# Sums of squares for the norms of K and Q: ScalarE accumulates them per 64 columns in the first two chunks

## The chip, the cores and the metric

The kernel runs on the 8 cores of one Trainium2 chip. Each core takes one sequence of the batch (4096 tokens of 1024 numbers) through the whole block, with no exchange between cores. A core has engines that run their own instruction streams and meet only at semaphores: TensorE (PE in the profile) multiplies, VectorE (DVE), ScalarE (ACT) and GpSimd (POOL) work element by element, and SyncE (SP) issues transfers. The metric is the device time of the slowest core in microseconds (us). The kernel before takes 2292.44 us (median of 3 runs, 2291.04 to 2293.73).

## The reference

For one core the reference is, in short:

```python
h = _rmsnorm(x, g_mix)
z = h @ w_in                                  # b, c, v, q, k, va, two gates
y_c = (b * causal_conv3(c * v)) @ w_conv_out
q = rope(_rmsnorm(q.reshape(S, 4, 2, 64), q_norm))   # per 64 columns
k = rope(_rmsnorm(k.reshape(S, 4, 2, 64), k_norm))
p = softmax(chunk_causal(q k^T / 8))          # one map for each half of a head
y_a = (rmsnorm_per_head((p[0] - lam * p[1]) @ va) * 0.8) @ w_attn_out
x = x + (sigmoid(gc) * y_c + sigmoid(ga) * y_a) @ w_o
x = x + (silu(h2 @ w_g) * (h2 @ w_u)) @ w_down       # h2 = _rmsnorm(x, g_ffn)
```

The change concerns the norm of K and Q. A row of 512 projected numbers falls into 8 groups of 64, and each group needs the sum of its 64 squares before it can be scaled.

## The kernel before, in words

The 4096 tokens are worked off in 8 chunks of 512 (`T`), j = 0 to 7. For a chunk, 4 tiles of 128 tokens are normalised and transposed (`N`), then projected to K, V and Q (`K`, `V`, `Q`; 8 matmuls of 512 columns into one PSUM bank for each tile), the convolution's inputs come out transposed (`CV`, 12 banks), and after them gates, attention, output projection, and the feed-forward part.

One list, `whole_order()`, holds the steps of the whole program as (kind, chunk, tile), and every engine walks through this same list and emits its own part of each step. Chunk 0 is laid out in `chunk_first()`, the main part of a later chunk in `chunk_main(j)`; `weave()` puts the attention of the chunk before (steps `S`, `P`, `OE`, `OH`, `ON`, `TO`) between the projections of the next one. So the order on each engine is fixed, and an engine that waits holds up all that stands behind it.

Dense results rotate through three PSUM banks. A step that opens a bank waits on PE until the last reader of the bank's former content has signalled (`bank_freed`). For K and Q that is semaphore `z`, raised by the third VectorE instruction of the step.

A K or Q step (64 of them, 8 per chunk; n is its number) goes so:

- PE: 8 matmuls (L736) into a bank.
- ACT: one Square of the bank, 128x512, into one of two halves of `scrQ` (L867), signal `zs`. It waits for the matmuls, and for `rq` of the step two before, as `scrQ` has two halves.
- DVE: waits for `zs` (L1091 and the wait ahead of it), multiplies the bank by the cosine table (L1091), and the swapped halves by the sine table (L1094, L1096, which raises `z` and so frees the bank); sums the squares of `scrQ` per 64 columns into `ss8` (L1098, signal `rq`); adds the two products (L1102).
- Once per four tiles (`RK`, `RQ`), DVE turns the 32 sums into inverse roots with 8 small instructions (L949 to L965); then `YK`/`YQ` scale each tile (L1116), PE transposes it (`TK`/`TQ`, L744), and ACT copies it out (L875).

Other names in the rows below: L880 is ACT's copy of V, L886 its copy of a convolution input, L927 the exponential of the scores, L935 the copy of an attention result (`OE`), L939 the squares with an accumulator over such a result (`OH`), L826 the transposes of the normalised result (`TO`), L818 the matmuls with the probabilities (`P`), L801 the scores (`S`), L750 the convolution inputs and gates, L1165 DVE's add of the output projection to x.

The Square is this line:

```python
nc.scalar.activation(out=scrQ[:, n % 2, :], in_=bank(*key)[:], func=AF.Square).then_inc(sm["zs"], 1)
```

Of the kernel before, what the change touches and what calls it, by code (L numbers as in the profile page):

```python
# [11 lines left out]
AF = mybir.ActivationFunctionType  # L12
ALU = mybir.AluOpType
AX = mybir.AxisListType
# [5 lines left out]
NST = S // T  # L20
# [422 lines left out]
def build_program():  # L443
    nc = bass.Bass("TRN2", target_bir_lowering=False, dynamic_dma_scratch_size=4096)
# [12 lines left out]
    with contextlib.ExitStack() as es:  # L457

        def sb(name, shape, dt):
            return es.enter_context(nc.sbuf_tensor(name, shape, dt))  # L460

        sm = {n: es.enter_context(nc.semaphore("s_" + n)) for n in SEMS}
# [28 lines left out]
        ss8 = sb("ss8", [128, 2, 3, 32], F32)  # L491
# [7 lines left out]
        scrQ = scrM[:, 1:3, :]  # L499
# [20 lines left out]
        def x1(j):  # L520
            return x1_last if j == NST - 1 else x1_big
# [9 lines left out]
        def bank(*key):  # L531
            return banks[tb.bank[key][0]]

        def bank_bf(*key):
            return bank(*key)[:].bitcast(BF16)
# [26 lines left out]
        def heads(n):  # L562

            return 16 * min(n, 8) + 8 * max(n - 8, 0)
# [264 lines left out]
        def act_program():  # L829
            ac = Once(nc.scalar, sm)  # L830
# [5 lines left out]
            for kind, j, i in tb.order:  # L836
                key = (kind, j, i)
# [8 lines left out]
                elif kind == "NS":  # L846
# [3 lines left out]
                    else:  # L850
                        ac.wait_ge("sqx", 4 * j + i)
                        if j == 1 and i == 0:
                            ac.wait_ge("xn", 4)
                    nc.scalar.activation(out=x_junk(j, i), in_=x_tile(j, i), func=AF.Square,
                                         accum_out=small[:, SM_SS + i:SM_SS + i + 1]).then_inc(sm["sqx"], 1)
# [6 lines left out]
                elif kind in ("K", "Q"):  # L862
                    n = 8 * j + i + (4 if kind == "Q" else 0)
                    ac.wait_ge("pe_d", done)
                    ac.wait_ge("rq", n - 1)
                    ac.wait_ge("bg", NFC * (j - 1))
                    nc.scalar.activation(out=scrQ[:, n % 2, :], in_=bank(*key)[:], func=AF.Square).then_inc(sm["zs"], 1)  # L867
                elif kind in ("TK", "TQ"):
                    bv = bank_bf(*key)[:, 0:512].rearrange("p (c k) -> p c k", c=4)
                    c0 = j * T + i * 128  # L870
# [5 lines left out]
                elif kind == "V":  # L876
                    ac.wait_ge("pe_d", done)
                    if j == 2:
                        ac.wait_ge("ms", 16 * len(MAIN))
                    nc.scalar.copy(out=Vs[:, j * 4 + i, :, 0:128], in_=bank(*key)[:].rearrange("p (h d) -> p h d", h=4)).then_inc(sm["v"], 1)  # L880
                elif kind == "CV" and CONV_SEQ[i][0] == "c":
                    c4 = 4 * j + CONV_SEQ[i][1]
                    ac.wait_ge("pe_d", done)
                    ac.wait_ge("mx", 8 * j)
                    ac.wait_ge("cv", 7 * (c4 - 1) + 6)
                    nc.scalar.copy(out=scrU[:, 0, 2:T + 2], in_=bank(*key)[:]).then_inc(sm["cu"], 1)  # L886
                elif kind == "GC":
                    ac.wait_ge("pe_d", done)
                    ac.wait_ge("cv", 7 * (4 * j + 4))
                    ac.wait_ge("mx", 8 * j + i - 1)  # L890
                    nc.scalar.activation(out=scrU[:, i % 2, 0:T], in_=bank(*key)[:], func=AF.Tanh, bias=hb[:, i:i + 1],
                                         scale=0.5).then_inc(sm["tg"], 1)
                elif kind == "GA":
                    ac.wait_ge("pe_d", done)
                    if i >= 3:
                        ac.wait_ge("am", 8 * j + i - 2)
                    else:
                        ac.wait_ge("rq", 8 * min(j + 2, NST))
                        ac.wait_ge("bg", NFC * j)
                    nc.scalar.activation(out=scrM[:, i % 3, :], in_=bank(*key)[:], func=AF.Tanh, bias=hb[:, 8 + i:9 + i],  # L900
                                         scale=0.5).then_inc(sm["ta"], 1)
                elif kind == "WO":
                    tile = 0 if i == 0 else 1 + i % 2
                    ac.wait_ge("x1", 8 * j + i + 1)
                    if i >= 3:
                        ac.wait_ge("xa", 7 * j + i - 2)
                    nc.scalar.activation(out=scrM[:, tile, :], in_=x1(j)[:, i, :], func=AF.Square).then_inc(sm["xsq"], 1)  # L907
                elif kind == "XR":
                    ac.wait_ge("pe_d", done)
                    ac.wait_ge("y", 8 * min(j + 1, NST - 1) + 8)  # L910
                    nc.scalar.copy(out=h2r, in_=bank(*key)[:]).then_inc(sm["rb"], 1)
                elif kind == "G":
                    ac.wait_ge("pe_d", done)
                    if i == 0:
                        ac.wait_ge("pe_d", G["XS", j, 0] + 1)
                    if i >= 3:
                        ac.wait_ge("bg", NFC * j + i - 2)
                    else:
                        ac.wait_ge("xa", 7 * (j + 1))
                    nc.scalar.activation(out=scrM[:, i % 3, :], in_=bank(*key)[:], func=AF.Tanh, scale=0.5).then_inc(sm["tf"], 1)  # L920
                elif kind == "S":
                    for k in (i, i + 1):
                        u, kts, is_first, is_last = tb.part[k]
                        w = 128 * len(kts)
                        ac.wait_ge("pe_s", k + 1)
                        ac.wait_ge("pe_p", k - 3)
                        nc.scalar.activation(out=Pb[:, k % 4, :, 0:w], in_=sc[k % 2][:, :, 0:w], func=AF.Exp,  # L927
                                             scale=0.125).then_inc(sm["ex"], 1)
                        if is_last:
                            ac.wait_ge("ex", k + 1)  # L930
                            nc.scalar.copy(out=Pb[64:128, k % 4, :, w - 128:w - 64], in_=zer[64:128]).then_inc(sm["mk"], 1)
                elif kind == "OE":
                    ac.wait_ge("pe_p", tb.first_part[j] + (i + 1) * (j + 1))
                    ac.wait_ge("oc", heads(4 * j + i // 4))
                    nc.scalar.copy(out=oS[:, i % 4], in_=ob[:, 0:258].rearrange("p (n d) -> p n d", n=2)).then_inc(sm["oe"], 1)  # L935
                elif kind == "OH":
                    for c in range(4):
                        ac.wait_ge("oc", heads(4 * j + i) + 4 + c)
                        nc.scalar.activation(out=oS[:, c, 1, 0:128], in_=oS[:, c, 0, 0:128], func=AF.Square,  # L939
                                             scale=128 ** -0.5, accum_out=nrm[:, 1, 0, 4 + c:5 + c]).then_inc(sm["osq"], 1)  # L940

        def dve_program():
            ve = Once(nc.vector, sm)
# [77 lines left out]
            for kind, j, i in tb.order:  # L1021
                key = (kind, j, i)
# [25 lines left out]
                elif kind == "N":  # L1048
                    ve.wait_ge("pe_d", done)
                    nc.vector.tensor_tensor(  # L1050
                        out=h1[:, j % 2, :, i * 128:(i + 1) * 128], in0=bank_bf(*key).rearrange("p (c k) -> p c k", c=8),
                        in1=cst[:, C_GMIX:C_GMIX + 8].unsqueeze(2).to_broadcast([128, 8, 128]), op=ALU.mult).then_inc(sm["h1"], 1)
                elif kind == "TB":
# [19 lines left out]
                    for qk, c0 in ((1, C_KN), (0, C_QN)):  # L1073
                        for kd in range(2):
                            g = (cst[:, c0:c0 + 64] if kd == 0 else gsw[:, qk, :]).rearrange("p (h d) -> p h d", h=2)
                            for hf in range(2):
                                nc.vector.tensor_tensor(
                                    out=tabs[:, 2 * qk + kd, :, hf * 32:(hf + 1) * 32],
                                    in0=csj[:, kd, :, :] if j >= 2 else trg[:, j, kd],
                                    in1=g[:, hf, :].unsqueeze(1).to_broadcast([128, 4, 32]), op=ALU.mult).then_inc(sm["tb"], 1)  # L1080
                elif kind in ("K", "Q"):
                    q = kind == "Q"
                    n = 8 * j + i + 4 * q
# [8 lines left out]
                                            op=ALU.mult).then_inc(sm["ro"], 1)  # L1092
# [2 lines left out]
                                            in1=t1[:, 0:32].unsqueeze(1).to_broadcast([128, 8, 32]), op=ALU.mult).then_inc(sm["ro"], 1)  # L1095
                    nc.vector.tensor_tensor(out=r3[:, :, 32:64], in0=b3[:, :, 0:32],  # L1096
                                            in1=t1[:, 32:64].unsqueeze(1).to_broadcast([128, 8, 32]), op=ALU.mult).then_inc(sm["z"], 1)
                    nc.vector.tensor_reduce(out=ss8[:, q, 0, 8 * i:8 * i + 8], in_=scrQ[:, n % 2, :].rearrange("p (g d) -> p g d", g=8),  # L1098
                                            axis=AX.X, op=ALU.add).then_inc(sm["rq"], 1)
                    ve.wait_ge("ro", 3 * n + 2)  # L1100
                    ve.wait_ge("z", n + 1)
                    nc.vector.tensor_tensor(out=z, in0=z, in1=rot[:], op=ALU.add).then_inc(sm["ro"], 1)  # L1102
                elif kind in ("RK", "RQ"):
                    q = kind == "RQ"
                    n0 = 8 * (2 * j + q)
                    ve.wait_ge("rq", n0 // 2 + 4)
                    rsqrt("rk", n0, ss8[:, q, 0, :], 1.0 / 64, ss8[:, q, 1, :], ss8[:, q, 2, :], ss8[:, q, 0, :])
                elif kind in ("YK", "YQ"):
                    q = kind == "YQ"
                    n = 8 * j + i + 4 * q  # L1110
                    ve.wait_ge("rk", 8 * (2 * j + q + 1))
                    ve.wait_ge("ro", 3 * (n + 1))
                    if n >= 2:
# [3 lines left out]
                        out=yq[:, n % 2, :].rearrange("p (g d) -> p g d", g=8),  # L1117
                        in0=scrZ[:, n % 4, :].rearrange("p (g d) -> p g d", g=8),
                        in1=ss8[:, q, 2, 8 * i:8 * i + 8].unsqueeze(2).to_broadcast([128, 8, 64]), op=ALU.mult).then_inc(sm["y"], 1)
                elif kind == "CV":  # L1120
# [7 lines left out]
                    elif what == "v":  # L1128
# [7 lines left out]
                        for dlt in (1, 0):  # L1136
                            ve.wait_ge("cv", b0 + 5 - dlt)
                            nc.vector.scalar_tensor_tensor(
                                out=y[:, 0:T], in0=u[:, dlt:T + dlt], scalar=cst[:, cw + dlt:cw + dlt + 1], in1=y[:, 0:T],
# [18 lines left out]
                elif kind == "WO":  # L1158
                    n = tb.xuse["W", j, i]
# [11 lines left out]
                elif kind == "H2":  # L1171
                    ve.wait_ge("rb", j + 1)
                    nc.vector.scalar_tensor_tensor(
                        out=h2[:, i, :], in0=x1(j)[:, i, :], scalar=cst[:, C_GFFN + i:C_GFFN + i + 1], in1=h2r,
# [12 lines left out]
                elif kind == "D2":  # L1187
                    n = tb.xuse["D", j, i]
# [18 lines left out]
                elif kind == "ON":  # L1207
# [7 lines left out]
                    if hh >= 1:  # L1215
                        ve.wait_ge("pe_d", G["TO", j - (i == 0), (i - 1) % 4] + 1)
                    nc.vector.tensor_tensor(out=onq[:], in0=oS[:, :, 0, 0:128], in1=nrm[:, 1, 1, 0:4].unsqueeze(2).to_broadcast([128, 4, 128]),
                                            op=ALU.mult).then_inc(sm["oc"], 1)
# [76 lines left out]
```

## Time and profile before

| | |
|---|---|
| median of 3 runs | 2292.44 us |
| profiled execution, slowest core's time | 2292.59 us |
| span of the profiled core (core 5), first to last instruction | 2291.5 us |
| spans of all cores | 2277.2 to 2291.5 us |
| mean granted TensorE clock, per core | 0.986 to 0.990 |
| PE busy | 2195.4 us, 96% |
| DVE busy | 1013.2 us, 44% |
| ACT busy | 1044.5 us, 46% |
| POOL busy | 210.6 us, 9% |

The span is 1.1 us shorter than the execution's own time. PE is busy for nearly the whole span, so the time can change by what keeps PE waiting, and by PE's own speed: PE runs at one of two clock levels, 2.4 GHz (1.00 in the profile's column) or 1.2 GHz (0.50), and a stretch in between shows a mean. An average over the span does not tell what happens in chunks 0 and 1, which take up the first 190 us; the stretches have to be looked at one by one.

### The profile page before, as it was taken

The page shows a single profiled execution, that of the slowest core. Times are in us where ns is not written, and L with a number is a line of the kernel's source. Part 1 is how long each engine was busy: PE and PEld are TensorE (multiplying, and loading weights), DVE is VectorE, ACT ScalarE, POOL GpSimd, SP SyncE. Part 2 cuts the span into 40 slices and gives each one's busy share as a digit, 9 for nine tenths or more (in the row PEclk, how much of TensorE's full clock was granted, in tenths as well). Part 3 has the DMA queues.
Part 4 walks back from the last instruction along what each step waited for, and adds up shares of the span by engine and source line. Part 5 has one row for each costly group of instructions (what it writes and reads, how often), then busy time and mean ns, then how long its engine had stood idle before and what let it go on. Part 6 is the DMA issues. An engine that isn't in the chain of part 4 may idle for free.

```text
span 2291.5 us, 48065 instructions; the slowest of 8 cores (2277.2 to 2291.5 us)
## 1 busy us (share of the span) xinstructions
PE 2195.4 (96%) x17024; PEld 1151.5 (50%) x17024; DVE 1013.2 (44%) x2069; ACT 1044.5 (46%) x1761; POOL 210.6 (9%) x620
## 2 busy tenths in 40 slices
PE   5879899899999999999999999999999999999899
PEld 2434444345554555555555555555555556555344
DVE  6665444544445434444345343443434343222342
ACT  3453343145433554345543555535665446664110
POOL 1001220011100210011100111001010001000100
PEclk9989899999999999999999999999999999999999
DMA  9664997768675643564345543455333454224644
GB/s 189 156 219 101 212 212 177 217 212 198 175 224 186 201 138 130 175 206 135 133 135 172 185 135 125 132 169 186 124 119 105 143 171 139 84 84 146 223 156 152
DMA packets 120841, 371.16 MB, mean 162 GB/s; under 512 B 13344, under 2 KB 14240, under 8 KB 120480
## 3 DMA queue, kind: packets, MB, share of 16 engines
q1 hardware_dynamic: 109264, 327.70, 44.2%
q0 software_dynamic: 11344, 40.38, 11.0%
q8 instruction: 143, 2.34, 0.4%
q14 instruction: 90, 0.74, 0.1%
HBM read 341.81 MB, written 66.58 MB: 178 GB/s over the span
## 4 chain that ended last, share of the span: by engine, by line
PE 85%; DMA 6%; DVE 3%; issue 3%; ACT 2%; SPq 1%; DVEq 0%; ACTq 0%; POOL 0%; POOLq 0%
PE bank L783 25%; PE bank L750 16%; PE bank L790 12%; PE ob L818 11%; PE sc L801 6%; PE bank L736 6%; PE bank L767 4%; PE bank L761 2%; PE bank L755 2%; DMA wsc<-wS 1%; DMA xr<-xT 1%; DMA out<-xr 1%; DMA wS<-wsc 1%; DMA big<-x 1%; ACT Pb L927 1%
## 5 line engine op out<-in xcount | busy, mean ns | idle before, releaser
L783 PE MATMUL bank<-h,wS 128*128 128x512 bf16 x2816 | 647.2, 379 | 4.8 <-DVE scrM L1178 3.0
L927 ACT ACTIVATE Pb<-sc 128x768 bf16<-128x768 f32 (+3 forms) x576 | 519.5, 950 | 192.0 <-PE sc L801 191.0
L783 PEld LDWEIGHTS bank<-h,wS 128*128 128x128 bf16 x2816 | 265.4, 98 | 282.4 <-issue 6.3
L750 PE MATMUL bank<-h,wS 128*128 128x512 bf16 x1600 | 379.1, 384 | 11.0 <-DMA wS<-wsc 8.4
L818 PE MATMUL ob<-Vs,Pb 128*128 128x129 bf16 x4224 | 332.9, 221 | 8.4 <-ACT oS L935 8.1
L790 PE MATMUL bank<-big,wS 128*128 128x512 bf16 x1408 | 326.9, 381 | 2.5 <-DVE kT L1165 1.6
L818 PEld LDWEIGHTS ob<-Vs,Pb 128*128 128x128 bf16 x4224 | 260.7, 98 | 103.8 <-issue 17.8
L1178 DVE SCALAR_TENSOR_TENSOR scrM<-scrM,bank 128x512 f32<-128x512 f32 x176 | 121.0, 688 | 353.6 <-ACT scrM L920 353.5
L750 PEld LDWEIGHTS bank<-h,wS 128*128 128x128 bf16 x1600 | 152.6, 99 | 194.0 <-issue 32.1
L920 ACT ACTIVATE scrM<-bank 128x512 f32<-128x512 f32 x176 | 104.8, 595 | 255.8 <-PE bank L783 255.5
L790 PEld LDWEIGHTS bank<-big,wS 128*128 128x128 bf16 x1408 | 133.7, 98 | 145.4 <-issue 7.8
L1186 DVE TENSOR_TENSOR big<-bank,scrM 128x512 bf16<-128x512 f32 x176 | 121.7, 692 | 147.1 <-PE bank L783 143.6
L801 PEld LDWEIGHTS sc<-qT,kT 64*128 64x128 bf16 x4224 | 119.1, 94 | 119.5 <-issue 115.7
L801 PE MATMUL sc<-qT,kT 64*128 64x128 bf16 x4224 | 169.6, 217 | 8.2 <-ACT Pb L927 5.0
L1191 DVE SCALAR_TENSOR_TENSOR xr<-bank,xr 128x512 f32<-128x512 f32 x64 | 44.2, 691 | 214.4 <-PE bank L790 213.6
L736 PE MATMUL bank<-wS,h 128*128 128x512 bf16 x576 | 135.0, 381 | 0.5 <-DMA wS<-wsc 0.5
L767 PE MATMUL bank<-mixT,wS 128*128 128x512 bf16 x512 | 120.5, 385 | 4.5 <-DVE mixT L1157 2.5
L900 ACT ACTIVATE scrM<-bank,small 128x512 f32<-128x512 f32 x64 | 44.0, 687 | 166.0 <-PE bank L750 160.1
L695 POOL TENSOR_TENSOR scrM<-scrM 128x512 f32<-128x512 f32 x56 | 71.0, 1268 | 417.3 <-ACT scrM L907 416.8
L1165 DVE SCALAR_TENSOR_TENSOR big<-bank,xr 128x512 f32<-128x512 f32 x56 | 38.7, 692 | 130.4 <-PE bank L767 89.2
L1091 DVE TENSOR_TENSOR scrZ<-bank,tabs 128x512 f32<-128x512 f32 x64 | 44.2, 691 | 108.2 <-ACT scrM L867 107.7
L935 ACT COPY oS<-ob 128x258 f32<-128x258 f32 x128 | 48.0, 375 | 88.9 <-PE ob L818 88.5
(147 smaller groups left out, 1772.5 us busy)
## 6 DMA issues: line engine op xcount, KB each, us to landing
wS<-wsc SPq DMA_DIRECT2D x400, 512.0 KB, 4.0
wS<-wblk POOLq DMA_DIRECT2D x65, 512.0 KB, 9.6
wsc<-wS SPq DMA_DIRECT2D x49, 512.0 KB, 8.7
xr<-xT SPq DMA_DIRECT2D x64, 256.0 KB, 5.2
xr<-x1s SPq DMA_DIRECT2D x64, 256.0 KB, 3.8
out<-xr SPq DMA_DIRECT2D x64, 256.0 KB, 3.6
x1s<-big SPq DMA_DIRECT2D x56, 256.0 KB, 5.0
xs<-x SPq DMA_DIRECT2D x26, 512.0 KB, 5.0
```

The source lines that it names most:

```text
L695: nc.gpsimd.tensor_tensor(out=scrM[:, 0, :], in0=scrM[:, 0, :], in1=scrM[:, 1 + i % 2, :], op=ALU.add).then_inc(sm["xa"], 1)
L736: ins = nc.tensor.matmul(bank(*key)[:], lhsT=h1[:, j % 2, k, i * 128:(i + 1) * 128], rhs=w512(b0 + k // 4, j, k % 4), start=(k == 0), stop ...
L750: ins = nc.tensor.matmul(bank(*key)[:], lhsT=w_(hf, j, o + k), rhs=h1[:, j % 2, k, :], start=(k == 0), stop=(k == 7))
L767: ins = nc.tensor.matmul(bank(*key)[:], lhsT=w_(H_WO + i // 2, j, (i % 2) * 8 + k), rhs=mixT[:, k, :], start=(k == 0), stop=(k == 7))
L783: ins = nc.tensor.matmul(bank(*key)[:], lhsT=w_(H_GU + i, j, o + k), rhs=h2[:, k, :], start=(k == 0), stop=(k == 7))
L790: ins = nc.tensor.matmul(bank("D", j, i)[:], lhsT=w_(H_DN + m // 16, turn(kind, j, i), m % 16), rhs=big[:, k, :], start=(k == 0), stop=(k ...
L801: ins = nc.tensor.matmul(sc[k % 2][:, n, m * 128:(m + 1) * 128], lhsT=kT[n * 64:(n + 1) * 64, h, kt * 128:(kt + 1) * 128], rhs=qT[n * 64:( ...
L818: ins = nc.tensor.matmul(ob[:, n * 129:(n + 1) * 129], lhsT=Pb[:, i % 4, n, m * 128:(m + 1) * 128], rhs=Vs[:, kt, h, 0:129], start=(is_fir ...
L920: nc.scalar.activation(out=scrM[:, i % 3, :], in_=bank(*key)[:], func=AF.Tanh, scale=0.5).then_inc(sm["tf"], 1)
L927: nc.scalar.activation(out=Pb[:, k % 4, :, 0:w], in_=sc[k % 2][:, :, 0:w], func=AF.Exp, scale=0.125).then_inc(sm["ex"], 1)
L1178: nc.vector.scalar_tensor_tensor(out=scrM[:, i % 3, :], in0=scrM[:, i % 3, :], scalar=1.0, in1=bank(*key)[:], op0=ALU.add, op1=ALU.mult).t ...
L1186: nc.vector.tensor_tensor(out=big[:, i, :], in0=bank(*key)[:], in1=scrM[:, i % 3, :], op=ALU.mult).then_inc(sm["bg"], 1)
```

## The change

In chunks 0 and 1 (16 of the 64 K and Q steps) the one Square of 512 columns is replaced by 8 Squares of 64 columns, each of which also sums its results into one column of `ss8` (`accum_out`). The signal `zs` comes with the last of them. The 16 sums of DVE (L1098) are left out. The roots of these chunks wait for `zs` in place of `rq`, and the counts of `rq` are lower by 16 everywhere.

```diff
                     ac.wait_ge("pe_d", done)
-                    ac.wait_ge("rq", n - 1)
+                    ac.wait_ge("rq", n - 17)
                     ac.wait_ge("bg", NFC * (j - 1))
-                    nc.scalar.activation(out=scrQ[:, n % 2, :], in_=bank(*key)[:], func=AF.Square).then_inc(sm["zs"], 1)
+                    if j <= 1:
+                        for g in range(8):
+                            ins = nc.scalar.activation(out=scrQ[:, n % 2, g * 64:(g + 1) * 64], in_=bank(*key)[:, g * 64:(g + 1) * 64], func=AF.Square,
+                                                       accum_out=ss8[:, n // 4 % 2, 0, 8 * i + g:8 * i + g + 1])
+                        ins.then_inc(sm["zs"], 1)
+                    else:
+                        nc.scalar.activation(out=scrQ[:, n % 2, :], in_=bank(*key)[:], func=AF.Square).then_inc(sm["zs"], 1)
...
-                        ac.wait_ge("rq", 8 * min(j + 2, NST))
+                        ac.wait_ge("rq", 8 * min(j + 2, NST) - 16)
...
-                    nc.vector.tensor_reduce(out=ss8[:, q, 0, 8 * i:8 * i + 8], in_=scrQ[:, n % 2, :].rearrange("p (g d) -> p g d", g=8),
-                                            axis=AX.X, op=ALU.add).then_inc(sm["rq"], 1)
+                    if j >= 2:
+                        nc.vector.tensor_reduce(out=ss8[:, q, 0, 8 * i:8 * i + 8], in_=scrQ[:, n % 2, :].rearrange("p (g d) -> p g d", g=8),
+                                                axis=AX.X, op=ALU.add).then_inc(sm["rq"], 1)
...
-                    ve.wait_ge("rq", n0 // 2 + 4)
+                    ve.wait_ge(*(("zs", n0 // 2 + 4) if j <= 1 else ("rq", n0 // 2 - 12)))
```

ScalarE in chunk 1, from the Square of tile K1 to that of tile K2. `Pb` holds the probabilities of the attention of chunk 0, `oS` its results. Before:

```order
L867 ACTIVATE scrM<-bank 128x512 [waits s_pe_d,s_rq]
L927 ACTIVATE Pb<-sc 128x2x128 [waits s_pe_s]
L931 COPY Pb<-zer 64x2x64 [waits s_ex]
L927 ACTIVATE Pb<-sc 128x2x256 [waits s_pe_s]
L931 COPY Pb<-zer 64x2x64 [waits s_ex]
L935 COPY oS<-ob 128x258 [waits s_pe_p]
L880 CAST Vs<-bank 128x4x128 [waits s_pe_d]
L935 COPY oS<-ob 128x258 [waits s_pe_p]
L867 ACTIVATE scrM<-bank 128x512 [waits s_pe_d,s_rq]
```

The same stretch of ScalarE after the change (its lines from L867 on are 2 to 6 higher):

```order
L869 ACTIVATE scrM,ss<-bank 128x64 [waits s_pe_d]
L869 ACTIVATE scrM,ss<-bank 128x64 x7
L933 ACTIVATE Pb<-sc 128x2x128 [waits s_pe_s]
L937 COPY Pb<-zer 64x2x64 [waits s_ex]
L933 ACTIVATE Pb<-sc 128x2x256 [waits s_pe_s]
L937 COPY Pb<-zer 64x2x64 [waits s_ex]
L941 COPY oS<-ob 128x258 [waits s_pe_p]
L886 CAST Vs<-bank 128x4x128 [waits s_pe_d]
L941 COPY oS<-ob 128x258 [waits s_pe_p]
L869 ACTIVATE scrM,ss<-bank 128x64 [waits s_pe_d]
L869 ACTIVATE scrM,ss<-bank 128x64 x7
```

Nothing changed places: eight Squares stand where one stood, ahead of the exponentials and of the copy of `ob`, and they no longer wait for VectorE.

VectorE in chunk 0, tiles Q2 and Q3 with the scaling of tile K3 (L1116) between them. Before:

```order
L1091 TENSOR_TENSOR scrZ<-bank,tabs 128x512 [waits s_zs,s_y]
L1094 TENSOR_TENSOR rot<-bank,tabs 128x8x32 [waits s_ro]
L1096 TENSOR_TENSOR rot<-bank,tabs 128x8x32
L1098 TENSOR_REDUCE ss<-scrM 128x8
L1102 TENSOR_TENSOR scrZ<-scrZ,rot 128x512 [waits s_ro,s_z]
L1116 TENSOR_TENSOR yq<-scrZ,ss 128x512 [waits s_pe_d]
L1091 TENSOR_TENSOR scrZ<-bank,tabs 128x512 [waits s_zs,s_y]
```

The same stretch of VectorE after the change (lines 6 or 7 higher):

```order
L1097 TENSOR_TENSOR scrZ<-bank,tabs 128x512 [waits s_zs,s_y]
L1100 TENSOR_TENSOR rot<-bank,tabs 128x8x32 [waits s_ro]
L1102 TENSOR_TENSOR rot<-bank,tabs 128x8x32
L1109 TENSOR_TENSOR scrZ<-scrZ,rot 128x512 [waits s_ro,s_z]
L1123 TENSOR_TENSOR yq<-scrZ,ss 128x512 [waits s_pe_d]
L1097 TENSOR_TENSOR scrZ<-bank,tabs 128x512 [waits s_zs,s_y]
```

The sum is gone from behind the instruction that frees the bank; the first product still waits for `zs`.

## Rows read from the trace of the kernel before

**Rows 1.** Windows: start:end, length, busy us (instructions) of PE, PEld, DVE, ACT, POOL; clock

```profile
17.00:59.20 42.20, 31.00 (x137) 12.92 (x138) 29.90 (x72) 13.26 (x22) 0.00 (x0) 0.88 1.04 188
116.60:183.20 66.60, 51.75 (x301) 23.93 (x299) 47.11 (x131) 30.26 (x75) 0.00 (x0) 0.89 0.57 183
190.00:216.00 26.00, 25.59 (x138) 11.69 (x137) 15.54 (x25) 9.18 (x15) 2.12 (x4) 1.00 0.62 114
```

**Rows 2.** Timeline, chunk 0: start us, us, engine, line, op, out<-in [idle <-releaser]

```profile
41.25 0.17 DVE L949 TENSOR_SCALAR ss<-ss 128x32 f32<-128x32 f32 x1
...
47.83 0.60 ACT L867 ACTIVATE scrM<-bank 128x512 f32<-128x512 f32 x1 [2.34 <-PE bank L736]
...
53.27 0.69 DVE L1091 TENSOR_TENSOR scrZ<-bank,tabs 128x512 f32<-128x512 f32 x1 [1.16 <-ACT scrM L867]
...
54.54 0.68 DVE L1098 TENSOR_REDUCE ss<-scrM 128x8 f32<-128x512 f32 x1
...
54.77 1.89 PE L736 MATMUL bank<-kT,h 128*128 128x512 bf16 x8 [0.41 <-DVE rot L1096]
55.14 0.68 DVE L1102 TENSOR_TENSOR scrZ<-scrZ,rot 128x512 f32<-128x512 f32 x1
...
59.19 3.61 PE L750 MATMUL bank<-h,Vs 128*128 128x512 bf16 x16 [0.51 <-DVE rot L1096]
```

**Rows 3.** Timeline, chunk 1, tiles K1 to K3

```profile
125.47 1.28 ACT L927 ACT_TABLE_LOAD   x1
...
129.18 0.61 PE L818 MATMUL ob<-Vs,Pb 128*128 128x129 bf16 x8 [2.03 <-ACT oS L935]
...
131.67 0.60 ACT L867 ACTIVATE scrM<-bank 128x512 f32<-128x512 f32 x1 [1.41 <-PE bank L736]
...
140.80 0.38 PE L826 MATMUL bank<-ident,onq 128*128 128x128 bf16 x4 [3.38 <-DVE onq L1217]
141.01 0.60 ACT L867 ACTIVATE scrM<-bank 128x512 f32<-128x512 f32 x1
...
143.28 5.90 PE L750 MATMUL bank<-h,Vs 128*128 128x512 bf16 x16 [1.33 <-DVE rot L1096]
```

**Rows 4.** Timeline, chunk 1, tiles Q1 to Q3

```profile
166.35 0.60 ACT L867 ACTIVATE scrM<-bank 128x512 f32<-128x512 f32 x1 [5.75 <-PE bank L744]
...
168.62 1.89 PE L736 MATMUL bank<-kT,h 128*128 128x512 bf16 x8 [0.20 <-DVE rot L1096]
...
172.93 1.89 PE L736 MATMUL bank<-kT,h 128*128 128x512 bf16 x8
...
176.26 0.57 ACT L867 ACTIVATE scrM<-bank 128x512 f32<-128x512 f32 x1
...
182.46 0.59 PE L826 MATMUL bank<-ident,onq 128*128 128x128 bf16 x4 [4.19 <-DVE onq L1217]
```

**Rows 5.** ScalarE's groups by form: xcount, busy us, mean ns, idle before

```profile
L927 ACT ACTIVATE Pb<-sc 128x1024 bf16<-128x1024 f32 x400 | 394.6, 1021 | 111.3 <-PE sc L801 110.8
...
L867 ACT ACTIVATE scrM<-bank 128x512 f32<-128x512 f32 x64 | 38.2, 596 | 92.0 <-PE bank L736 83.0 <-PE bank L744 8.7
L939 ACT ACTIVATE oS<-oS 128x128 f32<-128x128 f32 x128 | 38.0, 299 | 68.5 <-DVE oS L1205 68.2
...
L939 ACT ACTIVATION_READ_ACCUMULATOR oS<-oS 128x1 f32 x128 | 23.9, 187 | 0.0
```

**Rows 6.** Timeline of ScalarE: one Square between two accumulator reads

```profile
111.39 0.19 ACT L939 ACTIVATION_READ_ACCUMULATOR oS<-oS 128x1 f32 x1
111.48 0.29 ACT L939 ACTIVATE oS<-oS 128x128 f32<-128x128 f32 x1
111.69 0.19 ACT L939 ACTIVATION_READ_ACCUMULATOR oS<-oS 128x1 f32 x1
```

**Rows 7.** Timeline, a wait for a transfer behind chunk 1

```profile
224.89 1.10 SPq L630 DMA_DIRECT2D xr<-xT  x1
...
231.49 0.69 DVE L1165 SCALAR_TENSOR_TENSOR big<-bank,xr 128x512 f32<-128x512 f32 x1 [6.33 <-DMA xr<-xT]
```

## The prediction

> **What bounds the kernel now.** I read the shares of busy time first: PE is busy for 96% of the span, so only what makes PE wait counts. The change touches chunks 0 and 1 alone, so I then read windows. From 17 us to 59 us, chunk 0's K, V and Q, PE is busy for 31.0 of 42.2 us; from 116.6 to 183.2 us, the same work of chunk 1, for 51.8 of 66.6 us; from 190 us on it is full again (25.6 of 26.0 us) [rows 1]. In the first two stretches PE leaves 26 us free, DVE is the next busiest (29.9 and 47.1 us), and ACT is used less (13.3 and 30.3 us). By these shares alone, moving work from DVE to ACT looks good.
>
> The timeline says what each wait is made of. In chunk 0 a chain runs round all three engines: PE fills a bank, ACT squares it, DVE reads it (it waited 1.16 us for the Square), and PE's next Q tile waits for DVE to free the bank (0.41 us, then 0.51 us for the first convolution step) [rows 2]. The reader should see where the sum of squares stands in it: L1098 starts at 54.54, and PE starts at 54.77 on the release of L1096, which came before L1098. The sum is behind the release of the bank, the Square ahead of it. In chunk 1 the chain also passes through attention: the Square of K1 is followed on ACT by a table load, exponentials and the copy of `ob`, for which PE waited 2.03 us; K2's and K3's Squares follow, a wait of 3.38 us on DVE's normalised result lies between them, and PE then waits 1.33 us for K3's bank [rows 3]. Later Q2's matmuls wait 0.20 us for Q1's bank, Q3's start when Q2's is free, and the 4.19 us wait is for a DVE result that stands behind Q3 in DVE's order [rows 4].
>
> **What one Square costs now and then.** Before: 596 ns [rows 5]. Nothing in the trace squares 64 columns with an accumulator, so I bound it. By columns: 1024 take 1021 ns and 512 take 596 ns, 0.83 ns a column, so 64 take 596 - 448 x 0.83 = 0.224 us [rows 5]. Each is followed by an accumulator read of 187 ns [rows 5]; a read at 111.39 and the Square behind it at 111.48 are only 0.09 us apart, and the next read follows at 111.69, so that a pair of 128 columns, whose Square takes 299 ns, costs 0.30 us, about as much as the Square alone [rows 5, 6]. With 64 columns a pair is then 0.22 us. Eight take 1.8 us, and the last read ends 0.1 us later: 1.9 us in place of 0.6 us, e = +1.3 us (1.29 unrounded). Lower end: the read's own 0.19 us a pair, e = 1.0 us. Upper end: no gain from fewer columns, 0.30 us a pair, e = 1.9 us. I take 1.3, since the slope by columns comes from the very same kind of Square out of PSUM.
>
> The Trainium skill (ScalarE: Activation LUTs, What ACT_TABLE_LOAD costs) gives an ACTIVATE without pointer operands as 186 ns + 0.833 ns a column, with 93 ns of overlap between neighbours. The trace agrees for 128 columns: 293 ns by the rule, 299 ns measured [rows 5]. For 64 columns the rule makes 239 ns, and as an estimate e = 1.4 us in place of 1.3; my sum below would be 1 us larger.
>
> **What DVE gets.** L1098 takes 0.68 us, and the instruction behind it starts 0.60 us after it [rows 2]; s = 0.6 us less for each of the 16 tiles, 9.6 us in all. It counts only where DVE's own queue is the chain; where DVE waits for ACT or PE, it makes the wait longer.
>
> **Chunk 0, followed through.** K0's Square ends long before DVE reaches K0 (DVE builds the tables first). DVE gains 0.6 us at K0 and K1, which starts K2 on PE 0.6 us earlier; K2's and K3's longer Squares eat this: K3's products start 0.2 us later, and DVE ends K3 and starts the roots (41.25 [rows 2]) 0.4 us earlier. This is the first term, -0.4 us (between -1.2, if PE's clock rises earlier too, and +0.7, if ACT is the limit for all four). From there Q1 follows, its Square directly behind PE [rows 2]: +e. Its bank is the one that Q2 needs: Q2 starts later by as much, and its Square adds e; Q3 needs Q2's bank, and adds e. So c0 starts on PE 3e - 0.4 = 3.5 us later. The work behind it (the roots of Q, then the convolution) is DVE's, and DVE got rid of Q3's sum: 3e - s - 0.4 = +2.9 us. From 59 to 117 us all goes in the order of the list, from each other's results; I find nothing there that starts at a fixed time, as the weights for these steps landed before.
>
> **Chunk 1, followed through.** K0's e is hidden by PE's next matmuls. K1's Square pushes the table load, the exponentials and the copy that PE waits for: +e. K2's Square comes e later and takes e longer, then DVE, minus its sum: 2e - s at the wait of L826. K3's Square stands behind ACT's attention work, which has moved by as much, and adds e: PE's wait for K3's bank ends 3e - s later. Q0's is hidden: on DVE its products stand behind the normalisation of attention results, which arrives later. Q1 adds e, through its bank Q2 waits; Q2 adds e, through its bank Q3 waits; DVE, minus Q2's sum, delivers its part of `OH`, which ACT must finish before Q3's Square; Q3's Square adds e, and minus Q3's sum DVE reaches the result that L826 waits for at 182.46 [rows 4]. Chunk 1: 6e - 3s = 7.7 - 1.8 = +5.9 us.
>
> Clock: after PE's 3.38 us wait, 16 matmuls took 5.90 us, where 16 took 3.61 us at full clock [rows 2, 3]. Its wait of 2.03 us grows by e to 3.3 us, so K2's eight matmuls may now run at 1.2 GHz and cost up to (5.90 - 3.61) / 2 = 1.1 us on this chain. Between 0 and 1.1 I take half, 0.6 us.
>
> **Sum.** 9e - 4s - 0.4 + 0.6 = 11.6 - 2.4 - 0.4 + 0.6 = +9.4 us. From 190 us on PE is full, so nothing gives it back unless a wait behind it does. The profiled execution took 2292.59 us (span 2291.5 us, 1.1 us around it), which lies 0.15 us over the median; against the median: 2292.4 + 9.4 = 2301.8 us. With e at its ends 1.0 and 1.9, the sum is +6.8 and +14.9 us, 2299 to 2307 us. The wait on `rq` that ACT loses costs nothing now: every Square above waited for PE or for ACT's own queue.
>
> The sum rests on DVE not reading the bank while ACT does. DVE keeps its wait for `zs`. The Trainium skill states the reason (PSUM — Partial Sum Buffer, PSUM bank collisions raise a hardware error): two engines that read one bank at the same time collide, even at different columns. No run here shows that. Without the wait e would leave the chain; the code has it.
>
> **Rivals.**
> *DVE's relief wins (faster).* The place is DVE's queue in both stretches, its price 16s = 9.6 us if all of it counts and 4s + 0.4 = 2.8 us by the path above, if the Squares cost no more than before: 2282.8 to 2289.6 us. It decides from 9e < 4s + 0.4, e below 0.3 us, which is a pair of 0.1 us. For it: DVE's busy share [rows 1]. Against it: the release of the bank ahead of the sum, and the read alone takes 187 ns [rows 2, 5].
> *Pairs don't overlap.* If a Square of 64 columns and its read run one after the other (0.224 + 0.187 = 0.41 us), e = 8 x 0.41 - 0.6 = 2.7 us, and the sum is +22 us, 2314 us; halfway, with 0.30 us a pair, 2307 us. Against it: the 0.30 us with 128 columns [rows 6].
> *A later wait gives it back.* At 231.49 DVE had waited 6.33 us for a transfer of x, issued at 224.89 [rows 7]. Were that transfer free of PE's progress, it would take up to 6.3 of the 9.4 us: 2295.5 us, no change. For it: it is the largest wait behind chunk 1. Against it: SyncE issues it behind the output projection's results, so it moves along.
>
> **How the numbers follow.** A measurement of this kernel can tell from no change about 0.2%, 4.6 us: below 2287.9 us is faster, above 2297.0 us slower. Chances: the sum as worked out 0.58; a dearer pair 0.15; given back later 0.11, 0.06 of it within 0.2%; e near its lower end or partly covered elsewhere 0.06, within 0.2%; DVE's relief 0.10, 0.06 of it beyond 0.2%. So faster 0.06, same 0.16, slower 0.78. The range goes from the given-back case to somewhat over the upper end of e: 2295.5 to 2309 us.
>
> **What would show it.** The page after: ACT busy up by 16 x 8 x (0.224 + 0.187) - 16 x 0.6 = 43 us, as busy time counts overlapping instructions in full, DVE busy down by 11 us. Right: a first Square to the last read of about 1.9 us; L1097's waits for ACT grow in tiles Q1 to Q3 of chunk 0 and K1 to K3 and Q1 to Q3 of chunk 1; c0 starts on PE at about 62.7 us, the wait that ended at 182.46 ends near 191 us; from there the traces run in parallel. Wrong: first-to-last below 1.2 us; the same lateness at 62 us but none at 260 us (given back); or PE's waits at L736 and L750 on DVE unchanged.

## The result, and the profile after

The changed kernel takes 2299.32 us (median of 8 runs, 2295.91 to 2305.66) where the kernel before takes 2291.7 us beside it (median of 6 runs). Two further runs of the kernel before (2475 and 2622 us) fell into a slower state, in which some cores are granted a lower clock, and are left out here; medians and ratios in this document are of runs in the fast state. The ratio is 1.0033, with a 95% interval from 1.0022 to 1.0044: slower by 5 to 10 us. The forecast was 2301.8 us, in a range from 2295.5 to 2309.

The page of the profile after (core 5 again the slowest): span, busy time, share and instructions of the engines.

```profile
span 2295.6 us, 48270 instructions; the slowest of 8 cores (2282.8 to 2295.6 us)
PE 2192.6 (96%) x17024; PEld 1152.2 (50%) x17024; DVE 1005.1 (44%) x2053; ACT 1062.8 (46%) x2001; POOL 210.6 (9%) x620
```

DVE is busy for 8.1 us less, ACT for 18.3 us more. PE is not busy for longer (2192.6 us against 2195.4), so the loss shown by this page is in PE's waits. ScalarE's groups by form show the new pieces:

```profile
L869 ACT ACTIVATE scrM<-bank 128x64 f32<-128x64 f32 x128 | 26.4, 234 | 23.5 <-PE bank L736 23.5
L869 ACT ACTIVATION_READ_ACCUMULATOR scrM<-bank 128x1 f32 x128 | 25.9, 220 | 0.1
```

These durations overlap, so their sum, 0.45 us a pair, is not what a pair costs. The timeline of one tile (K3 of chunk 0), its first pairs and its last, shows the distance from Square to Square:

```profile
39.22 0.22 ACT L869 ACTIVATE scrM<-bank 128x64 f32<-128x64 f32 x1 [2.50 <-PE bank L736]
39.34 0.19 ACT L869 ACTIVATION_READ_ACCUMULATOR scrM<-bank 128x1 f32 x1
39.43 0.22 ACT L869 ACTIVATE scrM<-bank 128x64 f32<-128x64 f32 x1
39.53 0.20 ACT L869 ACTIVATION_READ_ACCUMULATOR scrM<-bank 128x1 f32 x1
39.63 0.22 ACT L869 ACTIVATE scrM<-bank 128x64 f32<-128x64 f32 x1
...
40.61 0.27 ACT L869 ACTIVATE scrM<-bank 128x64 f32<-128x64 f32 x1
40.71 0.25 ACT L869 ACTIVATION_READ_ACCUMULATOR scrM<-bank 128x1 f32 x1
40.94 0.58 ACT L886 CAST Vs<-bank 128x512 bf16<-128x512 f32 x1
41.07 0.69 DVE L1097 TENSOR_TENSOR scrZ<-bank,tabs 128x512 f32<-128x512 f32 x1 [1.92 <-ACT scrM L869]
```

A pair is 0.195 us, eight end 1.74 us after the start, and DVE begins 0.11 us later. A tile's Squares take e = 1.74 - 0.60 = 1.14 us more than before. Twelve of the 16 tiles of this core lie within 0.02 us of that; K1 of chunk 0 (1.95 us) and K2, K3 and Q1 of chunk 1 (1.86 to 1.87 us) take up to 0.2 us longer. The places that answer to [rows 2], in the timeline after:

```profile
55.80 0.22 ACT L869 ACTIVATE scrM<-bank 128x64 f32<-128x64 f32 x1 [1.84 <-PE bank L736]
...
57.72 0.69 DVE L1097 TENSOR_TENSOR scrZ<-bank,tabs 128x512 f32<-128x512 f32 x1 [2.28 <-ACT scrM L869]
58.33 0.41 DVE L1100 TENSOR_TENSOR rot<-bank,tabs 128x256 f32<-128x256 f32 x1
58.66 0.41 DVE L1102 TENSOR_TENSOR rot<-bank,tabs 128x256 f32<-128x256 f32 x1
59.18 0.69 DVE L1109 TENSOR_TENSOR scrZ<-scrZ,rot 128x512 f32<-128x512 f32 x1
59.22 1.89 PE L736 MATMUL bank<-kT,h 128*128 128x512 bf16 x8 [1.53 <-DVE rot L1102]
...
64.72 3.61 PE L750 MATMUL bank<-h,Vs 128*128 128x512 bf16 x16 [1.67 <-DVE rot L1102]
```

Where PE waited 0.41 us for Q2's bank and 0.51 us for Q3's, it now waits 1.53 us and 1.67 us. And those that answer to [rows 3] and [rows 4], chunk 1:

```profile
131.01 1.28 ACT L933 ACT_TABLE_LOAD   x1
...
134.72 1.02 PE L818 MATMUL ob<-Vs,Pb 128*128 128x129 bf16 x8 [3.12 <-ACT oS L941]
...
135.53 4.65 PE L736 MATMUL bank<-kT,h 128*128 128x512 bf16 x16
...
148.37 0.59 PE L826 MATMUL bank<-ident,onq 128*128 128x128 bf16 x4 [4.02 <-DVE onq L1224]
...
152.13 6.54 PE L750 MATMUL bank<-h,Vs 128*128 128x512 bf16 x16 [2.60 <-DVE rot L1102]
...
177.39 1.89 PE L736 MATMUL bank<-kT,h 128*128 128x512 bf16 x8 [0.66 <-DVE rot L1102]
...
182.79 1.89 PE L736 MATMUL bank<-kT,h 128*128 128x512 bf16 x8 [1.11 <-DVE rot L1102]
...
192.75 0.58 PE L826 MATMUL bank<-ident,onq 128*128 128x128 bf16 x4 [4.62 <-DVE onq L1224]
```

Every wait named in the prediction is there and longer: 2.03 became 3.12 us, 3.38 became 4.02, 1.33 became 2.60, Q2's 0.20 became 0.66, Q3's 1.11 is new, 4.19 became 4.62. The 16 matmuls behind the first of them (4.65 us) also took longer; before:

```profile
129.63 3.62 PE L736 MATMUL bank<-kT,h 128*128 128x512 bf16 x16
```

A few microseconds are hard to see in the clock time, so the experiments use a measure within the trace: on each core, the time from the start of K0's first Square in chunk 0 to the fourth gate tanh of the attention branch (behind Q3 of chunk 1, where PE is full again), and PE's idle time in it. The windows of core 5, before and after, in the columns of [rows 1]:

```profile
25.55:199.37 173.82, 143.86 (x794) 65.77 (x795) 127.27 (x307) 73.20 (x155) 3.18 (x6) 0.91 0.67 161
```

```profile
26.99:211.08 184.09, 146.09 (x794) 67.83 (x795) 119.38 (x291) 91.49 (x396) 3.34 (x6) 0.89 0.62 151
```

As a mean over the 8 cores, worked out from such windows of each, the length went from 173.7 to 182.6 us (+9.0) and PE's idle time, length less busy time, from 31.3 to 38.8 us (+7.5). The missing 1.5 us is PE's busy time: the same matmuls, at a lower mean clock (0.89 in place of 0.91 on core 5). Behind the measure the cores part: the slowest core's span grew by 4.1 us between these two profiles, the mean of all spans by 5.3 us (2284.7 to 2290.0).

### The profile page after: what moved, and what is told of

It is laid out like the page before. It is cut to its first block, busy times and chain, and to the rows that moved or that the text cites. A ratio compares the mean times of both kernels' runs of the same rounds, so it can differ in the third digit from the quotient of the medians.

```text
span 2295.6 us, 48270 instructions; the slowest of 8 cores (2282.8 to 2295.6 us)
## 1 busy us (share of the span) xinstructions
PE 2192.6 (96%) x17024; PEld 1152.2 (50%) x17024; DVE 1005.1 (44%) x2053; ACT 1062.8 (46%) x2001; POOL 210.6 (9%) x620
## 3 DMA queue, kind: packets, MB, share of 16 engines
q0 software_dynamic: 11344, 40.38, 11.0%
## 4 chain that ended last, share of the span: by engine, by line
PE 85%; DMA 4%; DVE 3%; ACT 3%; issue 3%; SPq 0%; DVEq 0%; POOL 0%; ACTq 0%; POOLq 0%
PE bank L783 26%; PE bank L750 15%; PE bank L790 11%; PE ob L818 11%; PE sc L801 6%; PE bank L736 6%; PE bank L767 4%; PE bank L761 2%; PE bank L755 2%; DMA out<-xr 2%; DMA xr<-xT 1%; ACT Pb L933 1%; DMA big<-x 1%; ACT scrM L869 1%; PE bank L730 1%
```

## The experiments

Theory P (place): the sum is taken by VectorE behind the instruction that frees the bank, the Square by ScalarE ahead of it; each microsecond by which a tile's Squares grow is paid about nine times, and the sums that went give 3 us. Rivals: VectorE's queue bounds these stretches (its relief should count in full); or ScalarE's added work costs wherever it stands; or the loss is of the left-out sums' own making.

All numbers of the measure are means of 8 cores unless said otherwise. The experiments ran on three chips: `nosum`, `keepsum` and `behind` on one, `behind0`, `parts4`, `qtail` and `krest` on a second, `again`, `parts16` and the second `behind0` on a third. Each ratio is against the kernel before on the same chip; the measure is compared across chips, with the profile of the kernel before shown above. `parts4`, `parts16`, `qtail`, `krest` and `again` have one or two executions each and no ratio: they rest on the measure alone.

| kernel | length, us | PE idle, us |
|---|---|---|
| before | 173.7 | 31.3 |
| before, second profile (`again`) | 175.8 | 30.2 |
| changed | 182.6 | 38.8 |
| `nosum` | 169.1 | 28.1 |
| `keepsum` | 186.5 | 42.3 |
| `parts4` | 176.7 | 33.1 |
| `parts16` | 203.2 | 51.0 |
| `behind` | 173.5 | 31.8 |
| `behind0` | 171.1 | 29.0 |
| `behind0`, second time | 172.2 | 29.4 |
| `qtail` (6 cores) | 179.6 | 36.6 |
| `krest` | 178.6 | 34.3 |

**again: the scatter of the measure.** The edit is none.

> The kernel before once more, for the scatter of the measure between two profiled executions: first Square to fourth gate tanh 173.7 us (mean of 8 cores), of them PE idle 31.3 us. Every theory expects the same numbers, within 1 us.

Length 175.8 us, idle 30.2 us: 2.1 us more and 1.1 us less, where 1 us was expected. Most of this is the clock. Cores 6 and 7 had a granted clock of 0.85 and 0.86 in the measured stretch, where the first profile has 0.91 to 0.93; core 6:

```profile
24.00:203.44 179.44, 151.71 (x778) 69.51 (x795) 127.58 (x307) 73.29 (x155) 3.18 (x6) 0.85 0.66 158
```

Cores 2 and 3 slowed near its end. On the four cores that kept their clock (0, 1, 4 and 5) the two profiles differ by 0.9 us in length and 0.4 us in idle time, as expected. A slower PE makes the length longer and the idle time shorter, so both are to be read only where the clock is alike. Of the two the idle time moves less, and it carries the verdicts below.

**nosum: VectorE's relief alone.**

```diff
-                    nc.vector.tensor_reduce(out=ss8[:, q, 0, 8 * i:8 * i + 8], ...)
+                    if n not in NOSUM:                     # NOSUM: the 16 steps of chunks 0 and 1
+                        nc.vector.tensor_reduce(out=ss8[:, q, 0, 8 * i:8 * i + 8], ...)
...
-                    rsqrt("rk", n0, ss8[:, q, 0, :], 1.0 / 64, ...)
+                    rsqrt("rk", n0, (one32[:] if j <= 1 else ss8[:, q, 0, :]), 1.0 / 64, ...)
```

> Left out in chunks 0 and 1: the sums of squares altogether (16 instructions of VectorE, and ScalarE's Square stays one of 512 columns); their roots are taken of a constant. Measure: the time from the first Square of K to the fourth gate tanh of the attention branch in chunk 0 (about 174 us in the kernel before, mean of 8 cores; the changed kernel has 9.0 us more). Theory (the sum stands behind the release of the bank, so it is worth little; only 4 of 16 are on the chain, at the 0.4 us that each saved in the changed kernel): 2 us less, time 2290.5. Rival (VectorE's queue is what bounds these stretches): 6 to 10 us less, time 2283 to 2287.

Ratio 0.9964 (0.9940 to 0.9988), 3 to 14 us faster; length 4.5 us less, idle 3.2 us less. By the measure the theory's 2 us were too low and the rival's 6 to 10 too high; the interval of the ratio takes in the rival's range, so the clock time does not decide. In full the 16 sums would be 9.6 us (16 x 0.60), so a third to a half of them counted. VectorE's busy time in the window is as low as in the changed kernel, which was slower:

```profile
25.42:195.26 169.84, 141.89 (x794) 65.74 (x795) 119.10 (x291) 73.12 (x155) 3.52 (x6) 0.93 0.72 166
```

**keepsum: ScalarE's part alone.** `ss8` gets its sums from ScalarE as in the changed kernel, and VectorE's sums go to a spare place.

```diff
-                    nc.vector.tensor_reduce(out=ss8[:, q, 0, 8 * i:8 * i + 8], ...)
+                    nc.vector.tensor_reduce(out=(small[:, 48:56] if n in ACC else ss8[:, q, 0, 8 * i:8 * i + 8]), ...)
```

> ScalarE squares and accumulates per 64 columns in chunks 0 and 1 as in the changed kernel, and VectorE's 16 sums stay too (they write to a place that nobody reads). Same measure. Theory: nine of the sixteen longer Squares are on the chain, 9 x 1.14 = 10.3 us more than before, time about 2303, and 1.3 us or more above the changed kernel. Rival (the loss comes from leaving out the sums, behind which the products' own latency was hidden): no more than before by over 3 us.

Ratio 1.0054 (1.0016 to 1.0093). Length 12.9 us over before (10.3 expected) and 3.9 us over the changed kernel; idle 11.1 us over before, 9.7 e. The theory stands, the rival that leaving out the sums did the harm falls. VectorE's relief is worth 3.6 us of idle time here and 3.2 us in `nosum`. Both numbers include what ScalarE's wait for `rq` was worth, which goes with the sums; the prediction put it at nothing, and no run takes it away alone.

**parts4 and parts16: the length of what stands ahead of the release.** The sums of 64 are left out in both, the roots are of a constant, as in `nosum`; ScalarE makes 4 accumulating Squares of 128 columns, or 16 of 32.

```diff
-                    nc.scalar.activation(out=scrQ[:, n % 2, :], in_=bank(*key)[:], func=AF.Square).then_inc(sm["zs"], 1)
+                        for g in range(4):
+                            ins = nc.scalar.activation(out=scrQ[:, n % 2, g * 128:(g + 1) * 128], in_=bank(*key)[:, g * 128:(g + 1) * 128], func=AF.Square,
+                                                       accum_out=junk[:, 16 * (n % 8) + g:16 * (n % 8) + g + 1])
+                        ins.then_inc(sm["zs"], 1)
```

> Half the pairs: 4 accumulating Squares of 128 columns per K and Q tile in chunks 0 and 1, VectorE's sums gone; the sums of 64 are left out, the roots are taken of a constant. The kernel without any sums has 169.1 us in the measure, the changed kernel (8 pairs, 1.14 us more per tile) 182.6, that is 11.8 us for each microsecond that a tile's Squares get longer. Theory (length of the Squares ahead of the release sets it): 4 pairs of 0.295 us are 0.65 us more per tile, 169.1 + 7.7 = 177 us. Rival (the accumulator itself, whatever the length): 181 us or more.

> Twice the pairs: 16 accumulating Squares of 32 columns per tile, VectorE's sums gone (the sums of 64 are left out, the roots are of a constant). PE's idle time in the measure was 28.1 us without any sums, 33.1 with 4 pairs (a tile's Squares 0.54 us longer), 38.8 with 8 (1.14 us longer): 9.3 times the lengthening. Theory: a pair is no shorter than 0.195 us, 16 take 3.3 us, 2.7 us more per tile, idle 28 + 9.3 x 2.7 = 53 us or a little more, as tiles join that were hidden. Rival (a pair gets shorter with its columns, 0.15 us): 2.4 us a tile, 1.8 more, idle 45 us.

A tile of `parts4` in the timeline, first and last pair:

```profile
40.04 0.28 ACT L879 ACTIVATE scrM<-bank 128x128 f32<-128x128 f32 x1 [1.14 <-PE bank L746]
40.21 0.19 ACT L879 ACTIVATION_READ_ACCUMULATOR scrM<-bank 128x1 f32 x1
40.31 0.27 ACT L879 ACTIVATE scrM<-bank 128x128 f32<-128x128 f32 x1
...
40.96 0.22 ACT L879 ACTIVATION_READ_ACCUMULATOR scrM<-bank 128x1 f32 x1
```

A pair of 128 columns is 0.25 us here, the tile 1.14 us, 0.54 us more than one Square. And one of `parts16`:

```profile
40.38 0.20 ACT L879 ACTIVATE scrM<-bank 128x32 f32<-128x32 f32 x1 [3.13 <-PE bank L746]
40.47 0.20 ACT L879 ACTIVATION_READ_ACCUMULATOR scrM<-bank 128x1 f32 x1
40.56 0.19 ACT L879 ACTIVATE scrM<-bank 128x32 f32<-128x32 f32 x1
...
43.02 0.33 ACT L879 ACTIVATION_READ_ACCUMULATOR scrM<-bank 128x1 f32 x1
```

A pair is about 0.17 us, the tile 2.97 us (40.38 to 43.35), 2.37 us more. The three kernels and `nosum` lack VectorE's sums alike and differ in ScalarE's Squares, and in what the roots are taken of. PE's idle time over that of `nosum`, divided by what a tile's Squares grew, is 5.0 / 0.54 = 9.3 for 4 pairs, 10.7 / 1.14 = 9.4 for 8 (the changed kernel), 22.9 / 2.37 = 9.6 for 16. The prediction counted nine. In length the same three are 14, 12 and 14, as PE's busy time grows too: a lower mean clock comes on top of the waits. `parts4` came out at 176.7 us where 177 was expected; `parts16` at an idle time of 51.0 us, where I had expected 53 from a floor of 0.195 us a pair. There is no such floor, and the rival's 0.15 us was too low as well.

**behind: the same work, behind the signal.** One Square of 512 columns, `zs`, and then 8 accumulating copies from SBUF.

```diff
                     nc.scalar.activation(out=scrQ[:, n % 2, :], in_=bank(*key)[:], func=AF.Square).then_inc(sm["zs"], 1)
+                    if n in ACC:
+                        ac.wait_ge("zs", n + 1)
+                        for g in range(8):
+                            ins = nc.scalar.activation(out=scrQ[:, n % 2, g * 64:(g + 1) * 64], in_=scrQ[:, n % 2, g * 64:(g + 1) * 64], func=AF.Copy,
+                                                       accum_out=ss8[:, n // 4 % 2, 0, 8 * i + g:8 * i + g + 1])
+                        ins.then_inc(sm["ac"], 1)
```

> One Square of 512 columns as before, signal, and then ScalarE accumulates per 64 columns from SBUF, 8 copies with accumulator, behind the signal; VectorE's 16 sums are gone as in the changed kernel. ScalarE does more work than in the changed kernel (0.5 us a tile), but none of it ahead of VectorE's read of the bank. Same measure. Theory (what costs is only the place ahead of the release): K1 of chunk 1 still delays the exponentials by 1.7 us, all else is hidden, VectorE's relief counts: -2.0 + 1.7, about 0 against before, time 2292. Rival (ScalarE's added work costs, wherever it stands): 9 us more or over, time 2301.

Ratio 1.0000 (0.9977 to 1.0024), length 173.5 us, idle 31.8 us: the values of the kernel before. The changed kernel has the same relief and less ScalarE work (1.74 us a tile; here 0.60 us ahead of the signal and 2.0 us behind it), and is 9.1 us longer, with 7.0 us more idle time. ScalarE is busier than in any kernel but `parts16`:

```profile
26.63:200.93 174.30, 142.31 (x794) 65.68 (x795) 119.34 (x291) 104.60 (x411) 3.18 (x6) 0.92 0.69 161
```

Here the rival "ScalarE's work costs wherever it stands" falls: 16 x 1.14 us ahead of the release cost 10.7 us of idle time over `nosum`, 16 x 2.0 us behind it 3.7 us. But it is not free where ScalarE's own queue is the chain. From K0 to Q3 of chunk 0 the kernel gained 2.2 us (28.7 against 30.9 us), between K0 and Q3 of chunk 1 it gave back 2.7 us (58.2 against 55.5). The wait that went from 2.03 to 3.12 us in the changed kernel is the longest here, since K1's copies stand between its Square and the exponentials:

```profile
126.27 1.28 ACT L941 ACT_TABLE_LOAD   x1
...
129.99 1.03 PE L826 MATMUL ob<-Vs,Pb 128*128 128x129 bf16 x8 [4.09 <-ACT oS L949]
```

**behind0: behind the signal, in chunk 0 alone.** The edit is that of `behind` with `ACC = set(range(8))`.

> As the kernel with the accumulating copies behind the signal, in chunk 0 alone; chunk 1 is as in the kernel before. Same measure (first Square to the fourth gate tanh, before 173.7 us). In the run with both chunks chunk 0 came 2.2 us earlier and chunk 1 gave it back. Theory (placement): 2 to 3 us less than before, time 0.1% less, too little to be told from no change by the clock time. Rival (work on ScalarE costs wherever it stands): more than before.

Ratio 0.9979 (0.9964 to 0.9993); length 171.1 us, idle 29.0 us: 2.5 us shorter than before. ScalarE after the Square of a Q tile of chunk 0, on core 0:

```profile
51.51 0.60 ACT L875 ACTIVATE scrM<-bank 128x512 f32<-128x512 f32 x1 [0.60 <-PE bank L744]
52.20 0.26 ACT L879 ACTIVATE scrM<-scrM 128x64 f32<-128x64 f32 x1
...
54.12 0.56 ACT L889 COPY kT<-bank 128x512 bf16<-128x512 bf16 x1
...
55.76 0.60 ACT L875 ACTIVATE scrM<-bank 128x512 f32<-128x512 f32 x1 [0.59 <-PE bank L744]
```

The copies take 1.9 us of a gap between two Squares of 4.25 us, and ScalarE still waits 0.6 us for PE before the next. It was timed again:

> The kernel with one Square, and the accumulating copies behind its signal in chunk 0 alone, timed again on whatever chip comes: the first time the ratio was 0.9979 (0.9964 to 0.9993). Theory (placement, 2.5 us earlier at the end of the measure): 0.9989. If it really beats the kernel before by more than that, the ratio stays at 0.998.

Ratio 0.9985 (0.9962 to 1.0009); length 172.2 us, idle 29.4 us. The two ratios agree with each other and with 2.5 us, 0.1%; the second interval takes in no change. That it beats the kernel before is shown by the measure (171.1 and 172.2 us against 173.7, and 174.5 on the cores of `again` that kept their clock) and by the first timing; by how much stays open. It beats the changed kernel in any case (182.6 us).

**qtail and krest: which tiles pay.** The change in tiles Q1, Q2, Q3 of both chunks alone, and in the other ten alone:

```diff
+ACC = {5, 6, 7, 13, 14, 15}                       # qtail
+ACC = {0, 1, 2, 3, 4, 8, 9, 10, 11, 12}           # krest
```

> The change in tiles Q1, Q2 and Q3 of chunks 0 and 1 alone, the other ten as before. Same measure (before 173.7, changed kernel 182.6). Theory of the prediction (these six are the bank's chain, 6e - 3s with e 1.14 and s 0.4): 5.6 us more. Rival (each of the sixteen tiles has the same share): 3.4 us.

> The change in the ten other tiles (K0 to K3 and Q0 of chunks 0 and 1), Q1 to Q3 as before. Same measure. Theory of the prediction (3e - s - 0.4 and up to 1 us of slow clock at K2 of chunk 1): 2.6 to 3.6 us more, most of it between K1 and Q0 of chunk 1. Rival (equal shares): 5.6 us.

`qtail`: cores 0 and 1 ran at a lower clock in this profile and are left out; the other six have 6.0 us more length and 5.2 us more idle time than the same six before. Theory: 5.6; rival: 3.4. `krest`: 4.9 us more length, 3.0 us more idle time; theory 2.6 us and up to 1 us of slow clock, rival 5.6. By idle time the two add up to 8.2 us, the whole change has 7.5 us. By length `krest` lies between theory and rival, nearer to the rival; in idle time, which scatters less, it is the theory's. Of `krest`'s length 2.7 us arise between K0 and Q0 of chunk 1, as the theory has it.

## Why the prediction was right, and where it missed

- *The mechanism.* The release of the bank stands behind the Squares and ahead of the sum. Shown by `behind` against the changed kernel: 9 us less with more ScalarE work, but behind the signal.
- *How near the sum came.* 9.4 us were forecast; 7.6 us came out in the time and 9.0 us in the measure. The count of nine and the waits held, but e was too large, the relief and the clock's share too small, and the first term had the wrong sign. These errors cancel in part, and that is luck.
- *e, what a tile's Squares take more.* Predicted 1.29 us, measured 1.14. The slope by columns gave 0.224 us for a pair of 64, the trace 0.195: the columns alone don't set a pair, as pairs of 32, 64 and 128 columns take 0.17, 0.195 and 0.25 us. The bounds (1.0 to 1.9) held it.
- *The rule of the Trainium skill on an ACTIVATE's length* (ScalarE: Activation LUTs, What ACT_TABLE_LOAD costs) would have given e = 1.4 us; the measurement, 1.14, decides. Its figure of 239 ns for a single one lies near the mean duration of 234 ns, but that mean is of durations that grow along the row; the first of K3 took 0.22 us. What it made of the pair did not agree.
- *How often e is paid.* Predicted 9, counted through both chunks; measured 9.3, 9.4 and 9.6 in idle time at three sizes. The result hangs on this number. By place, Q1 to Q3 bear it out (`qtail`); `krest` does so in idle time, less clearly in length.
- *What the sums give.* Predicted s = 0.6 us at four places and 0.4 us at the start, 2.8 us; measured 3.2 us of idle time in `nosum`, 3.6 between `keepsum` and the changed kernel. The single s was wrong: with the sum in place the next add starts 0.60 us after it [rows 2] and 0.93 us after L1096; without it the add starts 0.52 us after L1102, so that only 0.41 us is gained, as the add waits for the product ahead of it, which the sum used to cover. More places gave relief than the four: two errors against each other. The line of the kernel before that goes with these two distances:

```profile
54.21 0.41 DVE L1096 TENSOR_TENSOR rot<-bank,tabs 128x256 f32<-128x256 f32 x1
```

- *The first term, -0.4 us.* It had the wrong sign. Counted from K0's first Square, the roots of K start 0.4 us later on this core and 0.8 us later in the mean, not 0.4 us earlier. K1's longer Square was not covered: before, K1's first product on VectorE waited for nothing that the profile shows; now it waits for ScalarE and starts 0.65 us later (6.81 against 6.16 us after K0's first Square).

```profile
31.71 0.69 DVE L1091 TENSOR_TENSOR scrZ<-bank,tabs 128x512 f32<-128x512 f32 x1
```

```profile
33.80 0.69 DVE L1097 TENSOR_TENSOR scrZ<-bank,tabs 128x512 f32<-128x512 f32 x1 [0.96 <-ACT scrM L869]
```

- *The slow clock.* Predicted +0.6 us at K2 of chunk 1 on this core. PE's wait grew to 3.12 us, and the 16 matmuls behind it took 4.65 us where they took 3.62 before: 1.0 us at that place. Over the measure the busy time grew by 1.5 us in the mean, and by -2.2 to +3.9 us on single cores, so the size is not settled. On the four cores of `again` that kept their clock it moved by 0.5 us with no edit at all.
- *The sum at the end of chunk 1.* The wait that ended at 182.46 us ends at 192.75; this core started 1.4 us later in this profile (26.99 against 25.55), which leaves 8.9 us against 8.8 predicted without the clock term. c0 came 5.5 - 1.4 = 4.1 us later, 3.5 was predicted. As a mean over the cores, K0's Square of chunk 1 came 3.1 us later, where the prediction had 2.9.
- *What follows.* Predicted that nothing gives it back. The measure ends 9.0 us longer, the medians of the times differ by 7.6 us, and the interval of 5 to 10 us takes in both. The two profiles can't tell more: core 3, 7.4 us late at Q3 of chunk 1, ends its span 4.3 us earlier than before, core 2, 11.4 us late at the end of the measure, ends it 16.6 us later. Whether a part is given back behind chunk 1, which the prediction had as a rival with 0.11, stays open; no experiment was made on it.
- *Busy time of ACT.* Predicted +43 us, seen +18.3. The page counts overlapping instructions once: 16 x 1.14 = 18.2 us. DVE: 8.1 us less, 11 predicted, for the same reason. Both touch no term of the sum.

## What to carry to other kernels

When work is moved to a less busy engine, ask first on which side of a release it stands there: here VectorE's sum stood behind the instruction that freed the PSUM bank, and a third of it counted as idle time of PE (3.2 of 9.6 us); ScalarE's stood ahead of it and was paid nine times in sixteen. Eight accumulating instructions of 64 columns took 1.74 us, one plain Square of 512 columns 0.60 us. If the sums are to go to the other engine, put them behind the signal, and only where that engine's queue has a gap before something that others wait for.

## What the runs showed of the hardware

A pair of an accumulating Square and its accumulator read came every 0.17 us with 32 columns, 0.195 us with 64 and 0.25 us with 128 out of PSUM, though the durations of both grow along such a row, from 0.20 to over 0.30 us in the sixteenth pair of 32 columns. Durations of short instructions back to back are no measure of what they take; the distance of their starts is. And a short VectorE instruction between two dependent ones can cover the first one's completion: taking it away gave 0.41 us and not the 0.60 us by which it had delayed the next.
